# Attention output produced feature by token, without transposes of it

### What does this kernel compute?

```python
def _sliding_window_attention(q, k, v, sinks):   # 16 heads of 64, 2 key/value heads, T = 256
    ...
    m = jnp.maximum(jnp.max(s, axis=-1, keepdims=True), sink)
    p = jnp.exp(s - m)
    denom = jnp.sum(p, axis=-1, keepdims=True) + jnp.exp(sink - m)
    o = jnp.einsum('bnhgqk,bnkhd->bnqhgd', (p / denom).astype(v.dtype), vb)
    return o.reshape(B, T, Hq * hd)

def _hybrid_mixer(...):
    ...
    y_att = _sliding_window_attention(q, k, v, sinks) @ w_att_up
    ...
    hm = _head_rmsnorm(hm, mlstm_norm_g) * jax.nn.sigmoid(mo)
    y_m = hm @ w_mlstm_up
    g_att, g_m = jnp.split(jax.nn.sigmoid(gates), 2, axis=-1)
    return (g_att * y_att + g_m * y_m) @ w_out
```

### What was edited?

The values become the stationary operand, and p the moving one: one product of 512 columns and one of 256 give both heads of a pair with features on partitions. VectorE multiplies p by the reciprocal of its sums ahead of the transposes of p, and the transposes of the even pair move back by one unit. The output of attention is not transposed: VectorE copies it from PSUM, ScalarE rounds it into `act_hi` and VectorE subtracts into `act_lo`, three groups at the end of the gates stage and the fourth in the up stage. The mLSTM groups are transposed as before.

```diff
-    OUT_AT = {0: (0, 1), 1: (2,), 2: (3,), 3: (4,), 4: (5,), 5: (6,), 6: (7,)}
+    OUT_AT = {3: (4,), 4: (5,), 5: (6,), 6: (7,)}
 # TensorE
             def p_turn(n):
-                pe.wait_ge(p_ok, n + 1)
+                pe.wait_ge(p_norm, n + 1)
...
             def values(n, g):
                 pe.wait_ge(pt_ok, n + 1)
-                for hh in (0, 1):
-                    v0, v1 = (proj[:, tt, bass.ds(g * HD + OV, HD)] for tt in range(TT))
-                    pe.matmul(pm[:, hh * HD:(hh + 1) * HD], p_t[:, hh, 0, :], v0, start=True, stop=True)
-                    dst = pm[:, (2 + hh) * HD:(3 + hh) * HD]
-                    pe.matmul(dst, p_t[:, hh, 1, :], v0, start=True, stop=False)
-                    mm = pe.matmul(dst, p_t[:, hh, 2, :], v1, start=False, stop=True)
-                mm.then_inc(o_mm, 1)
+                v0, v1 = (proj[:, tt, bass.ds(g * HD + OV, HD)] for tt in range(TT))
+                pe.matmul(pm[0:HD, :].rearrange("p (h b t) -> p h b t", h=2, b=2), v0, p_t[:, :, 0:2, :],
+                          start=True, stop=False, skip_group_check=True)
+                pe.matmul(pm[0:HD, :].rearrange("p (h b t) -> p h b t", h=2, b=2)[:, :, 1, :], v1, p_t[:, :, 2, :],
+                          start=False, stop=True, skip_group_check=True).then_inc(o_mm, 1)
...
-                if n_ == 5:
+                if n_ == 6:
                     p_turn(2 * i)
...
                 if n_ == 15:
                     values(2 * i + 1, g)
-                    if i == 3:
-                        out_group(0)
-                        out_group(1)
...
             def out_group(g):
-                pe.wait_ge(o_ok, min(2 * g + 2, HQ // 2) if g > 1 else 4)
-                if g >= 4:
-                    pe.wait_ge(m_out, g - 3)
-                turn(g, 8 + g, lambda tt, k: proj[:, tt, k * P:(k + 1) * P] if k < 8
-                     else proj[:, tt, OMV + (k - 8) * P:OMV + (k - 7) * P])
+                pe.wait_ge(m_out, g - 3)
+                turn(g, 4 + g, lambda tt, k: proj[:, tt, OMV + (k - 8) * P:OMV + (k - 7) * P])
...
             def up(i, first):
-                if first:
-                    out_group(2)
-                    out_group(3)
 # ScalarE
+            def att_hi(g):
+
+                act.wait_ge(unit_used, 2 * (gp.c0 + 3 * gp.per) + 8 + g + 1)
+                act.wait_ge(o_ok, 2 * g + 2)
+                for k in (2 * g, 2 * g + 1):
+                    ins = act.copy(act_hi[:, k, :].rearrange("p (a t) -> p a t", a=TT), proj[:, :, k * P:(k + 1) * P])
+                ins.then_inc(xt_hi, 1)
...
                 if (i, n_) == (3, 15):
                     act.activation(proj[:, :, OO:OG], proj[:, :, OO:OG], ACT.Sigmoid).then_inc(proj_ok, 1)
+                    for g in range(3):
+                        att_hi(g)
...
                     split(ph, i, j, half, n)
+                    if first and n_ == 1:
+                        att_hi(3)
 # VectorE
             def soft_b(i, n):
                 dve.wait_ge(p_ok, n + 1)
                 link(dve.tensor_tensor(m_st[:, 7, :], m_st[:, 7, :], m_st[:, 6, :], ALU.add))
                 link(dve.reciprocal(m_st[:, 8, :], m_st[:, 7, :]))
+                for hh in (0, 1):
+                    for b, cols in ((0, slice(0, P)), (1, slice(P, 3 * P))):
+                        o = 2 * b + hh
+                        ins = dve.tensor_scalar(s_sb[:, hh, cols], s_sb[:, hh, cols], m_st[:, 8, o:o + 1], None, ALU.mult)
+                ins.then_inc(p_norm, 1)
+
+            def att_lo(g):
+
+                dve.wait_ge(xt_hi, 8 + g + 1)
+                for k in (2 * g, 2 * g + 1):
+                    split_ = [t[:, k, :].rearrange("p (a t) -> p a t", a=TT) for t in (act_lo, act_hi)]
+                    ins = dve.tensor_tensor(split_[0], proj[:, :, k * P:(k + 1) * P], split_[1].bitcast(F32),
+                                            ALU.subtract)
+                ins.then_inc(xt_lo, 1)

             def att_out(n):
                 dve.wait_ge(o_mm, n + 1)
-                for b in range(TT):
-                    dst = proj[:, b, bass.ds(n * (2 * HD), 2 * HD)].rearrange("p (a d) -> p a d", a=2)
-                    src = pm[:, 2 * b * HD:2 * (b + 1) * HD].rearrange("p (a d) -> p a d", a=2)
-                    ins = dve.tensor_tensor(dst, src, m_st[:, 8, 2 * b:2 * b + 2].unsqueeze(2).broadcast_to([P, 2, HD]),
-                                            ALU.mult)
+                for hh in (0, 1):
+                    dst = proj[hh * HD:(hh + 1) * HD, :, n * (2 * HD):(n + 1) * (2 * HD)]
+                    ins = dve.tensor_copy(dst, pm[0:HD, hh * T:(hh + 1) * T].rearrange("p (a t) -> p a t", a=TT))
                 ins.then_inc(o_ok, 1)
...
-                if n_ == 8:
                     soft_b(i, 2 * i)
...
+                if n_ == 14:
+                    soft_b(i, 2 * i + 1)
                 if n_ == 15:
-                    soft_b(i, 2 * i + 1)
                     if i == 3:
                         head_norms()
                         head_gates()
+                        for g in range(3):
+                            att_lo(g)
                     att_out(2 * i + 1)
...
+                    if first and n_ == 1:
+                        att_lo(3)
                     if first:
                         turn_split(OUT_AT.get(n_, ()), 8)
```

More of the change, by code:

```diff
@@ L351, in build @@
         p_ok = sem("p_ok")
+        p_norm = sem("p_norm")
         pt_mm = sem("pt_mm")
@@ L1145, in turn_affine @@
                 act.wait_ge(xt_mm, count + 1)
[L1146 to L1151, removed]
+                act.wait_ge(xt_lo, 8 + g - 1)
                 for k in (0, 1):
@@ L1473, in m_group @@
             def m_group(g):
-                turn_affine(g, 8 + g, lambda k: par[:, PAR["mg"] + k - 8:PAR["mg"] + k - 7], lambda k: 0.0)
+                turn_affine(g, 4 + g, lambda k: par[:, PAR["mg"] + k - 8:PAR["mg"] + k - 7], lambda k: 0.0)
             def up(i, first):
@@ L1483, in up @@
                         for g in OUT_AT.get(n_, ()):
[L1484 to L1487, removed]
+                            m_group(g)
                     if n_ == (5 if first else 3):
@@ L1950, in turn_split @@
                 for g in groups:
-                    dve.wait_ge(xt_f, count0 + g + 1)
+                    dve.wait_ge(xt_f, count0 - 4 + g + 1)
                     src = buf_a[:, g % 2, :].rearrange("p (k t) -> p k t", k=2)
```

### What does the profiler show before the change?

The page is one execution under the profiler, slowest core; times in us unless marked ns, Lnnn a source line. Parts: engine busy times, 40 slices in busy tenths (PEclk is TensorE's granted clock), DMA queues, the critical chain, the costliest instruction groups (busy, mean ns, idle before and its releaser), DMA issues.

```text
span 2122.2 us, 24024 instructions
## 1 busy us (share of the span) xinstructions
PE 2090.8 (99%) x9563; PEld 1728.6 (81%) x9563; DVE 1511.6 (71%) x1720; ACT 1000.4 (47%) x1257; POOL 4.6 (0%) x22
## 2 busy tenths in 40 slices
PE   7999999999999999999999999999999999999998
PEld 6788888888888878888888887888888888888886
DVE  6987987888788888786555889677555544555456
ACT  4577434443344455446555644554433444434444
POOL 0000000000000000000000000000000000000000
PEclk9999999999999999999999999999999999999999
DMA  9998998988899869975555689568655555556554
GB/s 353 386 383 299 331 323 322 327 329 281 308 336 328 284 217 327 321 244 171 160 160 162 237 287 311 200 230 308 211 183 189 195 183 197 179 198 198 182 175 159
DMA packets 249135, 539.70 MB, mean 254 GB/s; under 512 B 11584, under 2 KB 13888, under 8 KB 248384
## 3 DMA queue, kind: packets, MB, share of 16 engines
q1 hardware_dynamic: 248640, 538.04, 72.7%
q10 hardware_dynamic: 384, 0.13, 0.0%
HBM read 536.03 MB, written 2.10 MB: 254 GB/s over the span
## 4 chain that ended last, share of the span: by engine, by line
PE 92%; DVE 3%; DMA 1%; issue 1%; ACT 1%; SPq 1%; ACTq 0%; DVEq 0%
PE pa L636 15%; PE pa L639 15%; PE pa L638 15%; PE pb L636 14%; PE pb L639 14%; PE pb L638 14%; PE px L651 1%; DVE ada_acc L1542 1%; DMA raw<-in_ffn_w_in_dram 1%; DMA ada_s<-in_w_ada_dram 0%; DVE proj L2058 0%; DVE lo L1522 0%; ACT hi L1083 0%; PE px L719 0%; SPq L472 0%
## 5 line engine op out<-in xcount | busy, mean ns | idle before, releaser
L1522 DVE TENSOR_TENSOR lo<-raw,hi 128x1024 fp32r<-128x1024 f32 (+1 forms) x736 | 873.1, 1196 | 528.1 <-ACT hi L1083 527.4
L1083 ACT CAST hi<-raw 128x1024 fp32r<-128x1024 f32 (+1 forms) x736 | 754.5, 1029 | 1009.9 <-PE pa L639 492.1
L636 PE MATMUL pa<-hi,act_hi 128*128 128x512 f32 (+1 forms) x1056 | 413.9, 392 | 7.9 <-DVE act_lo L1589 4.0
L639 PE MATMUL pa<-hi,act_lo 128*128 128x512 f32 (+1 forms) x1056 | 408.5, 387 | 0.0
L638 PE MATMUL pa<-lo,act_hi 128*128 128x512 f32 (+1 forms) x1056 | 408.1, 386 | 0.0
L636 PE MATMUL pb<-hi,act_hi 128*128 128x512 f32 x1024 | 403.2, 394 | 0.0
L639 PE MATMUL pb<-hi,act_lo 128*128 128x512 f32 x1024 | 398.7, 389 | 0.0
L638 PE MATMUL pb<-lo,act_hi 128*128 128x512 f32 x1024 | 398.6, 389 | 0.0
L1620 DVE SCALAR_TENSOR_TENSOR ada_acc<-ada_w,cond,ada_acc 128x1024 f32<-128x1024 f32 (+1 forms) x240 | 275.3, 1147 | 6.4 <-DVE ada_acc L1620 0.5
L636 PEld LDWEIGHTS pa<-hi,act_hi 128*128 128x128 f32 x1056 | 198.7, 188 | 52.3 <-DVE act_lo L1589 5.2
L639 PEld LDWEIGHTS pa<-hi,act_lo 128*128 128x128 f32 x1056 | 198.5, 188 | 40.6
(11 more groups left out here) (298 smaller groups left out, 1373.7 us busy)
## 6 DMA issues: line engine op xcount, KB each, us to landing
raw<-in_ffn_w_in_dram SPq DMA_DIRECT2D x176, 1024.0 KB, 5.1
ada_w<-in_w_ada_dram SPq DMA_DIRECT2D x224, 512.0 KB, 6.1
raw<-in_ffn_w_out_dram SPq DMA_DIRECT2D x64, 1024.0 KB, 5.1
raw<-in_w_in_dram SPq DMA_DIRECT2D x64, 1024.0 KB, 5.1
ada_s<-in_w_ada_dram SPq DMA_DIRECT2D x64, 512.0 KB, 10.4
raw<-in_ffn_w_out_dram SPq DMA_DIRECT2D x32, 768.0 KB, 4.4
raw<-in_w_out_dram SPq DMA_DIRECT2D x16, 1024.0 KB, 5.3
raw<-in_w_att_up_dram SPq DMA_DIRECT2D x8, 1024.0 KB, 5.2
```

What stands on the lines that cost most here:

```text
L636: pe.matmul(ps, a_hi[:, k0 + kk, tok], w_hi, start=start and kk == 0, stop=False, skip_group_check=on)
L639: mm = pe.matmul(ps, a_lo[:, k0 + kk, tok], w_hi, start=False, stop=stop and kk == n - 1, skip_group_check=on)
L1083: act.copy(hi_of(ph, i, j, half)[:, 0:n, 0:w], raw[:, j % RING, 2 * half:2 * half + n, 0:w])\
L1522: dve.tensor_tensor(lo[:, j % RING, s, 0:w], raw[:, j % RING, s, 0:w], hi_of(ph, i, j, half)[:, 0:n, 0:w].bitcast(F32), ALU.subtract)\
```

### How long did it take before?

| what | value |
|---|---|
| median of 3 runs | 2123.57 us (2123.11 to 2124.22) |
| the profiled execution, its span | 2123.92 us, 2122.2 us |
| TensorE busy | 2090.8 us, 99% |
| VectorE busy | 1511.6 us, 71% |
| ScalarE busy | 1000.4 us, 47% |
| granted TensorE clock, mean | 0.997 of full speed |
| TensorE in the chain that ended last | 92% |
| one split on VectorE (line 1522), mean | 1196 ns |
| last pair: exponentials end on ScalarE, p is turned from | 1178.23 us, 1180.51 us |

### Faster or slower?

New time over old: 1.0013, so close to no change.

The changed kernel takes 2126.91 us (median of 20 runs, 2125.43 to 2128.20); the kernel before takes 2124.14 us in as many runs. The ratio is 1.0013 (95% interval 1.0007 to 1.0019), so the change costs about 2.8 us. The profiled execution has a span of 2123.7 us, after 2122.2 us before; it is the fastest of the 20.

What follows compares the result with a forecast made beforehand. TensorE was taken to bound the gates stage and the start of the up stage. Value products counted zero and 1.8 us of saved transposes became a 1.9 us wait, giving 2123.7 us, no change, range 2121.8 to 2125.6.

Steps and rivals of the forecast that it cites:

- TensorE bounds this stage: Gates stage and start of up stage: TensorE products run without a gap, so only TensorE time removed or a new wait counts.
- The value products come out even: Value products of each pair: two new products take 1.29 us against 1.28 us for six narrow ones; zero for eight pairs.
- The sixteen transposes saved become a wait: End of gates stage: about 1.8 us of transposes removed become a 1.9 us TensorE wait for the first up unit.
- Normalizing p first fits in the slack: Ahead of p's transposes: VectorE adds about 1.3 us after exponentials end at 1178.23; TensorE turns p at 1180.51, so it fits.

### Why was the prediction wrong?

The prediction was 2123.7 us, 0.1 us above the kernel before, with a range up to 2125.6; the change costs 2.8 us and comes out at 2126.91 us. The time stayed within 0.2%, as forecast, but it is not unchanged: the ratio is 1.0013 (1.0007 to 1.0019).

**TensorE bounds this stage: right.** From the first scores to the last turning of the mLSTM output the kernel before takes 218.05 us and the changed one 220.78 us. Of the 2.73 us between them, 2.5 us were found in steps and waits of TensorE.

**The value products come out even: wrong, and this is the step that failed.** It was reckoned that 512 and 256 moving columns take three times the 0.43 us of a 256-column product, 1.29 us, against 1.28 us for the six narrow products of before. That price came from a product with 128 stationary columns. The new products have 64, and a pair's values took 1.57 to 1.63 us. This is the main cause of the loss: 0.30 us for each of eight pairs, 2.4 us; the part of the gates stage that holds seven of them went from 184.65 to 186.78 us. With the stationary operand widened to 128 columns and all else of the products kept, the block took 1.29 us and that part 184.54 us. With the two new products issued twice the block grew by 1.29 us only (one run), so the surplus is paid at the change of width and back. The trace shows it as a weight load that is not hidden: the first narrow load starts with its product, after 0.35 us of issue (time in which the engine waits for nothing that the profile shows), and so does the first full one behind the values, after 0.39 us. An ordinary load starts 0.22 us ahead of its product. The kernel before shows the same uncovered loads (0.35 and 0.33 us) where its tile changes to 64 rows for the scores and back, so the sum had a warning on hand.

The Trainium skill, "TensorEngine Tiling (Array Packing)", Key Properties, states that changing the tiling mode drains TensorE. The trace fits this: on the way into the 64-column tile and out of it the loads start with their products, and the two changes come to about 0.3 us. The profile has no row for a drain itself.

**The sixteen transposes saved become a wait: right in its mechanism, and in its size partly by luck.** The forecast was 1.8 us saved and 1.9 us of new wait, since VectorE does six subtractions of the attention output between the gates of the mLSTM heads and the last copy of the attention output, all ahead of the split for the first unit of the up stage. The trace has 1.72 us of idle time at that unit, and 1.88 us against the step that TensorE makes there without a wait. With the rounding and the subtractions moved ahead of the head gates, where VectorE waits for a sigmoid anyway, the wait was gone and the time 1.0003 of the kernel before (0.9995 to 1.0012). But two misses cancel in the size. From the first subtraction to the first up unit 4.26 us passed (1189.60 to 1193.86), where 3.9 were counted; the copies alone took 0.84 us, not 0.65. And TensorE was free for that unit 10.55 us after it began to transpose the last pair's p, where 10.2 were counted, because that pair's values cost 0.35 us more. The unit itself started 12.4 to 12.6 us after that point, whatever these values cost: with them at the forecast 1.29 us (the widened operand) TensorE stood idle there for 2.23 us, with them issued twice for 0.50 us.

So the two costs hang together. Widening the operand alone brought the kernel only from 2.77 to 2.07 us above the kernel before, and the intervals of the two overlap. In its one trace the seven earlier pairs gave 2.24 us back, the eighth only lengthened the wait, and 1.6 us went behind the wait, where the granted clock fell to 0.50. With the wait removed first, widening took 2.13 us from the stretch and 1.5 us from the median (2124.15 to 2122.63 us).

**Normalizing p first fits in the slack: right.** For the last pair it ended 0.8 us before TensorE turned p, and no wait of TensorE for it appears at any pair. With the wide operand and the earlier split together the stretch was 1.34 us shorter than before and the time 0.9995 (0.9986 to 1.0004), so nothing else of the change costs as much as the transposes save. That this version beats the kernel before rests on the stretch of its one trace and is not shown by its interval.

The sum as it came out, against 0.1 us forecast: values +2.4, transposes -1.8, wait +1.9, together +2.5 us; the trace has 2.7 and the runs 2.8. The remaining 0.2 us were not traced.

### What carries over to other kernels?

On a TensorE that never idles, a product's price is to be taken from a row with the same weight tile, not only the same moving columns: here a 64-column tile between 128-column ones cost 0.3 us at each visit, and with unneeded columns loaded to keep the full width the products took the forecast 1.29 us. Work taken off the bounding engine must be followed to the engine that feeds it next: 1.8 us of transposes turned into 1.9 us of waiting, because the work that replaced them stood in front of a split that TensorE needed. Putting that work where its engine waits anyway brought it back. And work that gets cheaper where its engine has to wait soon after only lengthens the wait: the last pair's values took 1.29, 1.63 or 2.92 us, and the first unit of the up stage started at nearly the same distance behind that pair's transposes of p.

### What did the runs show that had not been expected?

- A visit to a 64-column weight tile cost 0.29 to 0.35 us, paid on the way in and out; with the two products of that width issued twice, the second lot cost only its 1.29 us.
- In the trace of the kernel whose stationary operand was widened to 128 columns, TensorE stood idle for 2.23 us at the first up unit, ran six products at a granted clock of 0.98, and was then granted 0.50 from 1193.90 to 1196.50. From the start of that unit to the last turning of the mLSTM output 14.01 us passed, against 12.41 us in the changed kernel, where the idle time was 1.72 us and the clock stayed at 1.00.
- That the longer wait brought the lower clock is not shown. Another idle time of 1.99 to 2.00 us, ahead of this part, stands in all six traces. In five of them the clock stayed at 1.00 behind it; in that of the kernel with the earlier split it fell to 0.50. The first row below is of TensorE by time, the second a stretch of the same trace (window, us, busy time and instructions of PE, PEld, DVE, ACT, POOL, then the granted clock of TensorE, the DMA share and GB/s):

```profile
785.02 0.50 PE L637 MATMUL pa<-hi,act_hi 128*128 128x512 f32 x1 [1.99 <-DVE act_lo L1669]
```

```profile
786.00:788.00 2.00, 2.00 (x6) 1.53 (x5) 2.00 (x7) 1.23 (x5) 0.00 (x0) 0.50 0.97 365
```
